# Softmax heads of a decoder layer: the weights multiply the token-major activations and the result W_v, in place of value panels of all tokens

**Profile.** The page is one execution under the profiler, slowest core; times in us unless marked ns, Lnnn a source line. Parts: engine busy times, 40 slices in busy tenths (PEclk is TensorE's granted clock), DMA queues, the critical chain, the costliest instruction groups (busy, mean ns, idle before and its releaser), DMA issues.

```text
span 812.6 us, 8241 instructions; the slowest of 8 cores (800.9 to 812.6 us)
## 1 busy us (share of the span) xinstructions
PE 620.1 (76%) x3569; PEld 312.8 (38%) x3569; DVE 194.7 (24%) x322; ACT 145.0 (18%) x220; POOL 52.7 (6%) x50
## 2 busy tenths in 40 slices
PE   1899999999989775989998666666666666566662
PEld 0666786898835332567732111111111111111110
DVE  3423598945222142246010000000000000000003
ACT  5413342422120242034120000000000000000002
POOL 1100234220121000000000000000000000000000
PEclk9899999999999995999899999999999999999997
DMA  8999999894686999899999999999999999999990
GB/s 250 316 332 339 335 325 315 302 227 142 208 284 196 329 342 334 291 332 344 345 327 342 345 345 348 326 342 347 344 334 338 346 341 339 328 345 344 348 335 24
DMA packets 38333, 251.44 MB, mean 309 GB/s; under 512 B 4653, under 2 KB 4797, under 8 KB 10454
## 3 DMA queue, kind: packets, MB, share of 16 engines
q1 hardware_dynamic: 32634, 230.70, 83.9%
q0 software_dynamic: 5376, 19.95, 7.9%
q10 hardware_dynamic: 288, 0.27, 0.1%
HBM read 249.62 MB, written 1.28 MB: 309 GB/s over the span
## 4 chain that ended last, share of the span: by engine, by line
DMA 57%; PE 36%; DVE 3%; ACT 1%; issue 1%; SPq 1%; POOL 0%; ACTq 0%; DVEq 0%
DMA raw<-weights_dram 55%; PE bank L1168 7%; PE bank L1169 6%; PE bank L1170 6%; PE bank L1138 4%; PE bank L1147 2%; PE bank L1153 2%; DMA late_pages<-vc_dram,idx 2%; DVE lo L780 1%; PE bank L1384 1%; PE bank L1214 1%; ACT whi L533 1%; DVE x_tok L888 1%; PE bank L1181 1%; SPq L415 1%
## 5 line engine op out<-in xcount | busy, mean ns | idle before, releaser
L1147 PE MATMUL bank<-raw,xa 128*34 128x512 f32 x704 | 169.0, 609 | 80.6 <-DMA raw<-weights_dram 80.6
L1153 PE MATMUL bank<-raw,hid_t 128*34 128x512 f32 x352 | 85.5, 609 | 46.5 <-DMA raw<-weights_dram 46.5
L1147 PEld LDWEIGHTS bank<-raw,xa 128*34 128x34 f32 x704 | 37.0, 113 | 203.8 <-DMA raw<-weights_dram 140.7
L1168 PE MATMUL bank<-xh,whi 128*128 128x258 f32 x320 | 96.3, 301 | 11.4 <-DVE lo L780 11.4
L1170 PE MATMUL bank<-xh,lo 128*128 128x258 f32 x320 | 93.6, 292 | 0.0
L1169 PE MATMUL bank<-xl,whi 128*128 128x258 f32 x320 | 93.5, 292 | 0.0
L780 DVE TENSOR_TENSOR lo<-raw,whi 128x2048 fp32r<-128x2048 f32 x28 | 64.1, 2288 | 50.4 <-ACT whi L533 50.4
L533 ACT ACTIVATE whi<-raw 128x2048 fp32r<-128x2048 f32 x28 | 53.5, 1912 | 106.3 <-DMA raw<-weights_dram 91.2
L1168 PEld LDWEIGHTS bank<-xh,whi 128*128 128x128 f32 x320 | 64.1, 200 | 19.5 <-DVE lo L780 13.8
L1101 DVE SCALAR_TENSOR_TENSOR hid<-bank,tk,gate 34x512 f32<-34x512 f32 x11 | 8.3, 752 | 244.3 <-ACT gate L747 244.3
L1169 PEld LDWEIGHTS bank<-xl,whi 128*128 128x128 f32 x320 | 64.2, 200 | 0.1
(11 more groups left out here) (281 smaller groups left out, 521.8 us busy)
## 6 DMA issues: line engine op xcount, KB each, us to landing
raw<-weights_dram SPq DMA_DIRECT2D x212, 1024.0 KB, 32.0
x_raw<-x_fm_dram SPq DMA_DIRECT2D x4, 516.0 KB, 9.9
raw<-x_tm_dram SPq DMA_DIRECT2D x2, 1024.0 KB, 6.3
cc<-cc_dram SPq DMA_DIRECT2D x1, 1161.0 KB, 12.1
mem_more<-mem_fm_dram POOLq DMA_DIRECT2D x1, 1024.0 KB, 12.0
mem_raw<-mem_fm_dram POOLq DMA_DIRECT2D x1, 1024.0 KB, 11.2
s<-s_dram SPq DMA_DIRECT2D x1, 512.0 KB, 13.6
o_sts_dram<-s POOLq DMA_DIRECT2D x1, 512.0 KB, 9.9
```

The lines of the kernel that those rows point to most:

```text
L1147: last = mm(out[HALVES[t], :], xa[:, 2 * i + j, :], raw[:, 512 * b:512 * b + 512], start=i == 0 and j == 0, stop=i == 7 and j == 1)
L1153: last = mm(wide(banks, n), stationary, raws[slot_of(w)][:, 512 * n:512 * n + 512], start=first, stop=final)
L1168: mm(out, whi[:, hs, cols], th[:, b, 0:n], start=b == 0, stop=False)
```

**Starting point.**

- median of 3 runs: 817.56 us (815.66 to 833.11)
- the profiled execution, its span on the slowest core: 814.5 us, 812.6 us
- TensorE (PE) busy: 620.1 us (76%)
- VectorE (DVE) busy: 194.7 us (24%)
- ScalarE (ACT) busy: 145.0 us (18%)
- moved by transfers: 251.44 MB, mean 309 GB/s
- an item of weights: 1,024 KB, 212 of them
- the chain that ended last: DMA 57%, PE 36%, DVE 3%

**Reference program.**

```
h = rmsnorm(x);  q, k, v, f, gq, gk, gv, gr, gg = split(h @ w_in)
softmax heads (8 x 128):  o = softmax(q k^T / sqrt(128) + decay, causal) @ v     # v = h @ W_v
    new tokens: the same over 2048 cached keys and values (16 pages of 128) and their own
gated linear heads (4): chunked recurrence with a decay per key channel, and a final state
x += concat(o, gated o) @ w_out
x += cross attention (4 heads, 256 memory tokens);  x += swiglu(x) (width 5632);  y = rmsnorm(x)
returned too: k, v, f of all tokens, states, memory keys and values
```

**Modification.** Before, v was projected for all tokens and then weighted. Now the softmax weights, scaled by the norm of the tokens and split into a high and a low part, multiply the raw token-major activations (two new items, `xf`, split like panels); the result (2,048 by 8 heads x 32 tokens, scaled by the gains) multiplies W_v, which comes as eight chunks in place of eight panels. Those chunks also give v of a core's own columns, which is an output. The scores and the softmax are done at items 23 to 29 instead of 30 to 40, the linear heads' steps and the pages of cached values stand at other items, and the queries' last two chunks come ahead of the value chunks.

```diff
-    out += some("qr", 17, 18) + some("v", 0, 8) + some("qr", 18, 20) + some("xt", 0, 2) + some("gv", 0, 8)
+    out += some("qr", 17, 18) + some("xf", 0, 2) + some("qr", 18, 20) + some("v", 0, 8) + some("xt", 0, 2) + some("gv", 0, 8)
...
-PANELS = [w for w in range(ITEMS) if ORDER[w][0] in ("k", "v", "gk", "mk", "mv")]
+PANELS = [w for w in range(ITEMS) if ORDER[w][0] in ("k", "xf", "gk", "mk", "mv")]
...
-SUM_STEPS, EXP_STEPS, DECAY_STEPS, SCORE_STEPS, WEIGHT_STEPS = (29, 31, 33, 36), (30, 32, 35, 37), (31, 35, 36, 37), (34, 35, 36, 38), (35, 36, 37, 39)
+SUM_STEPS, EXP_STEPS, DECAY_STEPS, SCORE_STEPS, WEIGHT_STEPS = (29, 30, 31, 33), (29, 30, 31, 33), (30, 31, 32, 34), (30, 31, 33, 35), (31, 32, 34, 36)
...
-KEY_STEPS, VALUE_STEPS = [17 + 13 * j // PAGES for j in range(PAGES)], (35, 36, 37, 39, 40, 41, 43, 45)
+KEY_STEPS, VALUE_STEPS = [17 + 13 * j // PAGES for j in range(PAGES)], range(33, 33 + PAGES // 2)
...
+            def take_fox_weights():
+
+                act.wait_ge(S("pt_ps"), 1)
+                act.activation(flat(pth), bank[6][:, :], copy).then_inc(S("pt_sb"), 1)
+
+            def take_blocks(i):
+
+                for n in range(4 * i, 4 * i + 4):
+                    act.wait_ge(S("zf_ps"), n + 1)
+                    for e in range(2):
+                        b = 2 * n + e
+                        ins = act.activation(zf[:, b, :], blocks_bank(n)[:, 256 * e:256 * e + 256], copy, scale=gains[:, G_MIX, b:b + 1])
+                    ins.then_inc(S("zf_sb"), 1)
...
-                elif w == 35:
+                elif w == 26:
                     softmax(0)
...
             def softmax_sum(k):
                 dve.wait_ge(S("sc_exp"), k + 1)
...
+                ch.link(dve.reciprocal(sm[:, 6:8], sm[:, 4:6]))
+                for g in range(2):
+                    ins = stt(sc[:, g, :], sc[:, g, :], sm[:, 6 + g:7 + g], rstd[:, 0:NP_], ALU.mult, ALU.mult)
+                ins.then_inc(S("sc_p"), 1)
+
+            def fox_weights_low():
+
+                dve.wait_ge(S("pt_sb"), 1)
+                tt(flat(ptl), bank[6][:, :], flat(pth), ALU.subtract).then_inc(S("pt_lo"), 1)
...
-                if w == 34:
-
-                    dve.wait_ge(S("qr_done"), 4)
-                    softmax_max(0, bank[7], True)
-                elif w == 37:
+                if w == 25:
+
+                    softmax_max(0, bank[6], True)
+                elif w == 27:
                     softmax_sum(0)
...
+            def fox_blocks(w, i):
+
+                hs = PANEL_OF[w] % HIS
+                hi = whi[:, hs, :].rearrange("p (c k d) -> p c k d", c=2, k=2)
+                lo = los[slot_of(w)].rearrange("p (c k d) -> p c k d", c=2, k=2)
+                for n in range(4 * i, 4 * i + 4):
+                    if n >= 3:
+                        pe.wait_ge(S("zf_sb"), n - 2)
+                    for e in range(2):
+                        b = 2 * n + e - 8 * i
+                        out, c, cols = blocks_bank(n)[:, 256 * e:256 * e + 256], b // 4, slice(P * (b % 4), P * (b % 4) + P)
+                        for k in range(2):
+                            mm(out, hi[:, c, k, cols], pth[:, k, :], start=k == 0, stop=False)
+                            mm(out, hi[:, c, k, cols], ptl[:, k, :], start=False, stop=False)
+                            last = mm(out, lo[:, c, k, cols], pth[:, k, :], start=False, stop=k == 1)
+                    last.then_inc(S("zf_ps"), 1)
...
+            def fox_values(w, n, q):
+
+                raw = raws[slot_of(w)]
+                for b in range(4):
+                    for j in range(4):
+                        h = 4 * n + j
+                        mm(bank[6 - 3 * n][OWN * j:OWN * j + OWN, 0:P], zf[:, 4 * q + b, OWN * h:OWN * h + OWN],
+                           raw[:, 512 * b + P * j:512 * b + P * j + P], start=q == 0 and b == 0, stop=q == 3 and b == 3)
+                whole_depth(w, bank[n], q)
...
+                elif stage == "xf":
+                    if i == 0:
+                        pe.wait_ge(S("pan_evac"), H + GH)
+                        pe.wait_ge(S("pt_lo"), 1)
+                    fox_blocks(w, i)
+                elif stage == "v":
+                    if i == 0:
+                        pe.wait_ge(S("zf_sb"), 8)
+                    elif i == 4:
+                        pe.wait_ge(S("e_exp"), GH)
+                    fox_values(w, i // 4, i % 4)
...
-            def fox_out():
-                pe.wait_ge(S("vt_sb"), H)
-                pe.wait_ge(S("pt_sb"), 1)
-                for h in range(H):
-                    for k in range(2):
-                        last = mm(bank[2][:, OWN * h:OWN * h + OWN], v_tok[:, k, P * h:P * h + P], pt[:, k, h // 4, OWN * (h % 4):OWN * (h % 4) + OWN],
-                                  start=k == 0, stop=k == 1)
-                last.then_inc(S("fox_o"), 1)
...
-        "qr": chunks_of(np.concatenate([fq, gq, gr], 1)), "k": panels_of(fk), "v": panels_of(fv), "gk": panels_of(gk), "gv": value_halves(gv),
+        "qr": chunks_of(np.concatenate([fq, gq, gr], 1)), "k": panels_of(fk), "v": chunks_of(fv), "gk": panels_of(gk), "gv": value_halves(gv),
```

More of the change, by code:

```diff
@@ L79 @@
 POS = {item: w for w, item in enumerate(ORDER)}
-PANELS = [w for w in range(ITEMS) if ORDER[w][0] in ("k", "v", "gk", "mk", "mv")]
+PANELS = [w for w in range(ITEMS) if ORDER[w][0] in ("k", "xf", "gk", "mk", "mv")]
 PANEL_OF = {w: p for p, w in enumerate(PANELS)}
-VALUE_PANELS = [("v", i) for i in range(H)] + [("mv", i) for i in range(XH)]
-TURNS = [POS[p] + (1 if p[0] == "mv" else 2) for p in VALUE_PANELS[:-1]]
-SUM_STEPS, EXP_STEPS, DECAY_STEPS, SCORE_STEPS, WEIGHT_STEPS = (29, 31, 33, 36), (30, 32, 35, 37), (31, 35, 36, 37), (34, 35, 36, 38), (35, 36, 37, 39)
+PROJECTED = [w for w in PANELS if ORDER[w][0] != "xf"]
+TOKEN_ITEMS = [w for w in range(ITEMS) if ORDER[w][0] in ("xf", "xt")]
+TURNS = [POS["mv", i] + 1 for i in range(XH - 1)]
+XF0, XF1, V0, V_END = POS["xf", 0], POS["xf", 1], POS["v", 0], POS["v", 7] + 1
+SUM_STEPS, EXP_STEPS, DECAY_STEPS, SCORE_STEPS, WEIGHT_STEPS = (29, 30, 31, 33), (29, 30, 31, 33), (30, 31, 32, 34), (30, 31, 33, 35), (31, 32, 34, 36)
 GV_ITEMS = [(0, 0), (1, 0), (0, 1), (1, 1), (2, 0), (3, 0), (2, 1), (3, 1)]
@@ L238, in build @@
     mh, ml = tile("mh", X0, C, MEM, dt=f32r), tile("ml", X0 + C * T * 4, C, MEM, dt=f32r)
-    hid_t = tile("hid_t", X0, FB, O)
+    zf, hid_t = tile("zf", X0, C, H * OWN), tile("hid_t", X0, FB, O)
     KV0 = place(C * T * 4)
     x_raw = tile("x_raw", KV0, C, T)
-    kT, v_tok = tile("kT", KV0, H, T), tile("v_tok", KV0 + H * T * 4, 2, H * P)
+    kT = tile("kT", KV0, H, T)
+    vo_tok, vo_low = tile("vo_tok", KV0 + H * T * 4, 2, 512, parts=O), tile("vo_low", KV0 + H * T * 4 + 4096, 2, 512, parts=O)
     more_pages = tile("more_pages", KV0 + H * T * 4, 2, H * P)
@@ L289, in build @@
     sc, pt = tile("sc", A0, 2, NP_), tile("pt", A0 + 2048, 2, 2, P)
-    qr_tmp, qr_last = tile("qr_tmp", A0, 2, 512, parts=O), new("qr_last", 512, parts=O)
+    pth, ptl = tile("pth", A0 + 2048, 2, H * OWN, dt=f32r), tile("ptl", A0, 2, H * OWN, dt=f32r)
+    QL0 = place(2048)
+    qr_tmp, qr_last, oh = tile("qr_tmp", A0, 2, 512, parts=O), tile("qr_last", QL0, 512, parts=O), tile("oh", QL0, 2, P)
     x_own = tile("x_own", A0, C, O)
@@ L359, in build @@
         HEAD_IN, PARAM_IN = 16 * 2, 16 * 2
-        QR_BANKS = (5, 2, 5, 5, 2)
+        QR_BANKS = (5, 2, 5, 5, 2, 0, 1)
         OUT_BANKS, XO_BANKS, DN_BANKS, GU_BANKS, TURN_BANKS = (2, 3), (0, 1), (5, 6), (7, 0), (3, 1)
@@ L378, in panel @@
             kind, i = ORDER[w]
-            first = {"v": 0, "mv": H}.get(kind)
-            return kind, i, None if first is None else first + i
+            return kind, i, i if kind == "mv" else None
         def panel_bank(w):
-            return bank[PANELS.index(w) % 2]
+            return bank[PROJECTED.index(w) % 2]
         def turned_bank(v):
@@ L389, in gated, with blocks_bank @@
         def gated(c):
-            return qr_last if c == 4 else qr_tmp[:, c % 2, :]
+            return qr_last if c == 4 else vo_low[:, c - 5, :] if c > 4 else qr_tmp[:, c % 2, :]
+        def blocks_bank(n):
+            return bank[(0, 1, 6)[n % 3]]
         def key_buffer(j):
@@ L409, in load @@
                     sp.wait_ge(S(name), value)
-                source = io["x_tm"][ORDER[w][1]] if ORDER[w][0] == "xt" else io["weights"][w - 2 * (w > XT0)]
+                source = io["x_tm"][ORDER[w][1]] if w in TOKEN_ITEMS else io["weights"][w - sum(w > t for t in TOKEN_ITEMS)]
                 sp.dma_start(raws[slot_of(w)], source).then_inc(S(arrival(w)[0]), 16)
@@ L535, in qr_low @@
             def qr_low(c):
-                act.wait_ge(S("w_used"), POS["qr", 4 * c + 3] + 1)
-                if c >= 2:
+                act.wait_ge(S("w_used"), (POS["qr", 4 * c + 3] if c < 5 else POS["v", 4 * c - 17]) + 1)
+                if 2 <= c < 5:
                     act.wait_ge(S("qr_done"), c - 1)
+                elif c == 5:
```

(129 more changed lines are left out.)

29 lines of the change are left out of this document (12 added, 17 removed).

**Outcome.** New time over old: 1.0064, so slower.

The changed kernel takes 821.15 us (median of 6 runs, 819.44 to 824.04) against 816.96 us before; the ratio is 1.0064, with a 95% interval of 1.0039 to 1.0089. It is slower, by about 5 us. Some executions run in a slower state, in which the cores of one die show a lower granted clock (0.80 beside 0.96 in one of them); medians here are over all runs, and ratios compare the fast ones alone. The profiled execution has its slowest span on core 3, 820.1 us; the page before showed core 2, 812.6 us.

A forecast was written before the change was run, and what follows sets the result against it. The prediction took weight transfers to bound the kernel from 500 us on, with earlier queue standstills paid at the end. 40 us of hole, less 12 us staying and 6 us for added transfers, gave 22 us: 817.6 to about 795 us, range 782 to 808.

The forecast's parts named there:

- the weights bound the kernel from 500 us on: From 500 us transfers run at share 1.00 and 339 GB/s with TensorE waiting; any earlier queue standstill is paid at the end.
- The hole: From 160 to 260 us transfers move 202 GB/s against 339, at TensorE's pace: 40 us of transfer time lost.
- TensorE saves about 11 us of work in the stage: Value panels' 47.6 us and weights-times-values products' 3.74 us give way to 28 us; TensorE saves some 11 us.
- its narrow products: In each of the eight value chunks, 16 narrow matmuls were put at 1.6 us, beside 1.84 us as in a query chunk.
- 12 us of the hole stay: Of the 40 us lost from 160 to 260 us, 12 us were taken to remain after the change.
- the ring refills as it is emptied: In the value stage, chunks run near the transfer's own pace, so the ring of weight panels refills while being emptied.
- The chain of pages: Counter-effect: cached-value pages, taking up to 13.73 us to land, gate all eight of their steps before the token items.
- a few us: Ahead of the stage, VectorE, already busy 54.54 of 60 us, also gets the softmax: a cost of a few us.
- the chain of decayed heads, four turns over four engines: Counter-effect in the stage: this chain has fewer panels to hide behind; no size of its own was given.
- the two added transfers cost 6 us: The change adds two weight transfers, 2.1 MB together, which were to cost 6 us.
- The forecast for the other side: Heads, pages and softmax stretch the stage to its old length, the hole stays whole, added transfers cost 6 us: 823 us.

**Why the prediction was wrong.**

**The main cause.** The prediction was 795 us; the kernel went from 816.96 to 821.15 us. It is slower because TensorE, spared the work on the value panels, waited instead: 10.1 to 14.1 us on each core for pages of cached values, whose eight steps were drawn together ahead of the token items, and 8.2 us instead of 2.0 us for VectorE, whose backlog of cached key pages the first product of weights and tokens has to wait out. With the pages' steps put back to their old places, half of them behind the start of the token items, the kernel took 814.78 us; with VectorE relieved of the key products 814.02 us; with both 804.82 us. So the saving was lost, and on top of it 2.1 MB more had to be moved. Over the first 500 us the transfers ran at 307 GB/s before and at 307.5 GB/s after (medians of the cores), which is 0.25 MB more; the 1.8 MB still missing are 5 us at 340 GB/s, and 5 us were measured.

**That the weights bound the kernel from 500 us on, and that transfer time lost before is paid at the end: right.** The transfers ran at 339 to 342 GB/s from 500 to 700 us in both. The same sum of bytes, less the 2.1 MB, gives 1 us of gain for the kernel with the pages' steps put back (312 GB/s over the first 500 us) and 11.5 us with both edits (319 GB/s); 2.0 and 11.0 us were measured. The hole, the stretch from 160 to 260 us in which the transfers fall short of that rate, was forecast from the core with the lowest rate, 202 GB/s; the median core had 217.5 GB/s, so it was some 36 us and not 40 us. After the change it moved rather than closed: 229 GB/s from 160 to 260 us, but 308.5 instead of 325 GB/s in the 60 us ahead of it.

**That TensorE saves about 11 us of work in the stage: right in kind, too small.** The products of weights and tokens took 7.4 and 5.8 us on core 3 (12 us were forecast), a value chunk 2.85 us: 1.84 us as forecast, and 1.01 us for its narrow products, which were put at 1.6 us from no row of the trace. That makes 13 + 23 us in place of 47.6 + 3.74 us, some 15 us saved.

**That 12 us of the hole stay, and that the ring refills as it is emptied: the step that failed.** The whole hole stayed. The chain of pages was named, with its landing time of up to 13.73 us, and so was VectorE, with "a few us"; but both were put into one round sum and not worked out along the items. Drawn from items 35 to 45 to items 33 to 40, the eight steps have some 5 us of other work between them. A pair of page buffers came back 13.4 and 16.0 us after its step where TensorE waited for it: about 1 us each to issue its two pages, and 11.93 and 14.48 us until the second had landed. With two pairs that makes a step every 7 to 8 us, and this sets the pace. VectorE's in-order queue could be read from before as well: it worked 54.54 of the 60 us ahead of the stage, and the new product stands behind its last key page, where a value panel needed only a split made two items earlier. The two edits that take these waits away were worth 16.3 us together.

**That the chain of decayed heads, four turns over four engines, might have too few items to hide behind** did not come about: TensorE has no wait for VectorE at their scores after the change, and a stop of 1.9 us there before is gone.

**That the two added transfers cost 6 us** is neither shown nor refuted. The forecast for the other side (the hole whole, the transfers added, 823 us) came close in its time and in its sum of bytes, but it laid the whole hole to heads, pages and softmax together, and no wait for the heads shows in the trace. With the pages' steps back at their old places the last transposes end at 249.9 us (249.8 us before) and the ratio is 0.9975, with the transfers in place: they are no bar to a kernel as fast as the one before. In the changed kernel the queue stood 19.3 us at one later load, so without the two transfers it may only have stood there longer; no run tried it.

What stays open: with both edits the kernel is 16.3 us under the changed one, but 2.4 us of that were to be had before the change too, and 804.82 us is still 10 us above the forecast. Waits for pages of 4.1 to 7.4 us and of 1.4 to 1.8 us for VectorE are left in it. Whether more buffers for pages would take the first away wasn't tried.

**What to carry to other kernels.**

When work is taken from the engine that looks busy, write down for each item of the shortened stage what it waits for, and give every side chain its round trip: two pairs of buffers that each need 13 to 16 us to come back serve a step every 7 to 8 us, not every 5 us, however little the engine has to do. Look at an in-order engine's queue for what stands ahead of the new operation, not only at its busy share. And where transfers bound the rest of the kernel, compare what has been moved by the end of the stage, before and after, less what the change adds: that told the time of the changed kernel and of its four variants within 1.5 us, and missed by 3 us only for the kernel before with its key products left out. Moving the one load at which the queue stood for 19.3 us, by contrast, gave back only 4.3 us.

**What the runs showed that was not expected.**

A page of cached values, 512 KB by its shape of 128 x 1,024 values of 4 bytes, took 11.93 and 14.48 us to land where it was waited for; an estimate from 342 GB/s, the rate late in the kernel, is 1.5 us. In those 10 us stretches on core 3 the queues together were nearly full (the columns are as above; the last two are the share of the DMA engines and GB/s):

```profile
200.00:210.00 10.00, 9.53 (x122) 4.61 (x120) 2.36 (x9) 0.00 (x0) 3.75 (x4) 1.00 1.01 315
210.00:220.00 10.00, 5.45 (x48) 2.46 (x48) 0.00 (x0) 0.00 (x0) 1.87 (x2) 0.66 0.97 317
220.00:230.00 10.00, 8.80 (x105) 3.42 (x101) 1.11 (x3) 0.87 (x2) 3.74 (x4) 1.00 0.95 305
230.00:240.00 10.00, 2.14 (x17) 0.92 (x21) 0.00 (x0) 0.00 (x0) 0.00 (x0) 0.66 0.88 305
240.00:250.00 10.00, 10.00 (x91) 4.05 (x82) 1.05 (x2) 0.94 (x3) 0.00 (x0) 0.83 0.38 126
250.00:260.00 10.00, 9.37 (x30) 3.00 (x29) 0.23 (x1) 1.73 (x3) 0.00 (x0) 1.00 0.21 87
```

Weights were loaded while TensorE stood for the pages that landed beside them, and then, while the queue stood, the share fell to 0.21. The Trainium skill says on its page "DMA: Bandwidth & Descriptors", section "Issuing engines are not separate DMA queues", that transfers started by different engines run on the same 16 engines and interleave. The trace agrees, with landings of 11.93 and 14.48 us while the share was 0.88 to 1.01. On core 2 before, two pages issued at 240.41 and 241.65 us, with a share of 0.37 and 0.42 over the next 10 us, landed in 4.2 and 4.8 us. A full share does not make every landing long: one page, issued at 210.74 us on core 2 after, landed in 6.1 us at a share of 0.99.

Each wait also cost more than its length. After 9.06 us without work the group of eight matmuls on cached values took 1.94 us, where the group ahead of the wait took 1.07 us, and with the two groups behind it some 2.7 us were lost beyond the wait; the granted clock was 0.66 in the stretch from 230 to 240 us and 0.90 from 160 to 260 us, against 0.97 on the page before. The nearly doubled duration is the lower of the clock's two levels, 1.2 instead of 2.4 GHz.
